# The second layer's gate modulation: from TensorE strips and fp32 rows to sums over k blocks on VectorE and rounded products of ones

### What is the reference?

```python
def adaln(cvec, w, b):
    m = jax.nn.silu(cvec) @ w + b            # w: 1024 x 3072
    return jnp.split(m, 3, axis=-1)

for i in range(DEPTH):                       # DEPTH = 2
    shift, scale, gate = adaln(c, ada_w[i], ada_b[i])
    cshift, cscale, cgate = adaln(c_ctx, ada_w[i], ada_b[i])
    h = rms_norm(x, pre_g[i]) * (1.0 + scale) + shift
    hc = rms_norm(xc, pre_g[i]) * (1.0 + cscale) + cshift
    ...                                      # y: attention and w_out of this layer
    x = x + gate * rms_norm(y, post_g[i])
    if not last:
        xc = xc + cgate * rms_norm(yc, post_g[i])
```

### Which lines change?

The gate weights of the second layer become loads of their own (`ada1g`), placed behind `out0` and behind chunk 2 of `in1`. VectorE multiplies each k block (128 x 512) by a column of `c` and sums eight of them in `gate1`, rounds the sum and its rest into two blocks of `act_hi` and `act_lo`, and TensorE spreads them with two rounded products of `ones`, now behind unit (0, 0) of `out1`. The strips, ScalarE's moves and the fp32 rows are gone for this layer.

```diff
-BESIDE_IN1 = {(0, 0): 4, (1, 1): 5}
-GATE_IN1 = {(1, 0): 0, (2, 2): 1}
+SUMMED_BESIDE1 = {1: range(4, 5), 2: range(5, 6), 3: range(6, 7), 8: range(7, 8)}
...
-            if stage == "in1" and c < 2:
-                plan += both("ada1", 4 + c)
+            if (stage, c) in (("out0", 1), ("in1", 2)):
+                plan += both("ada1g", int(stage == "in1"))
...
-            if stage == "ada0g":
-                emptied[n] = (s_sumused, h + 1)
+            if stage in ("ada0g", "ada1g"):
+                emptied[n] = (s_sumused, h + 1 if stage == "ada0g" else 2 * c + h + 3)
...
+        def gate_parts1(c):
+            return [buf[:, 2 * c:2 * c + 2, XT * P:] for buf in (act_hi, act_lo)]
+
+        def gate_sum1(c):
+            return gate1[:, c * COLS:(c + 1) * COLS]
...
                 if l:
-                    pe.wait_ge(*moved(("ada1", 4 + c, 0)))
+                    pe.wait_ge(s_sumsplit, 2 * XT + c + 1)
                     o = begin(name)
-                    pe.matmul(o, sel[:, s, :], mod_rows(1, 4 + c), start=True, stop=True).then_inc(bank_full(name), 1)
+                    hi, lo = gate_parts1(c)
+                    o2 = o.rearrange("p (a n) -> p a n", a=2)
+                    pe.matmul(o2, ones[:], hi, start=True, stop=False)
+                    pe.matmul(o2, ones[:], lo, start=False, stop=True).then_inc(bank_full(name), 1)
                     return
...
-                if n < len(units) and units[n] in BESIDE_IN1:
-                    for h in range(2):
-                        ada_half("ada1", BESIDE_IN1[units[n]], h)
...
-                if n < len(units) and units[n] in GATE_IN1:
-                    gate_row(1, 0, GATE_IN1[units[n]])
...
             gemm_unit("out1", 0, 0)
+            for c in range(2):
+                gate_row(1, 0, c)
             to_feature("turn_o1", [1], zbuf)
...
-                if n and units1[n - 1] in BESIDE_IN1:
-                    part = BESIDE_IN1[units1[n - 1]]
-                    move(mod_rows(1, part), ("ada1", part, 0))
...
+            def gate_block1(c, k):
+
+                h, kk = divmod(k, HALF_KT)
+                n = load_no[("ada1g", c, h)]
+                if kk == 0:
+                    dve.wait_ge(landed[n % RAW], landed_at[n])
+                w, value, total = raw_view(n)[:, kk, :], cols[:, k:k + 1], gate_sum1(c)
+                dve.wait_ge(*seq.last)
+                done = s_sumused if kk == HALF_KT - 1 else s_v
+                if k:
+                    ins = dve.scalar_tensor_tensor(out=total, in0=w, scalar=value, in1=total, op0=ALU.mult, op1=ALU.add)
+                else:
+                    ins = dve.tensor_scalar(total, w, value, None, ALU.mult)
+                seq.note(ins.then_inc(done, 1), done)
+
+            def gate_hi1(c):
+                dve.wait_ge(*seq.last)
+                hi = gate_parts1(c)[0]
+                total = gate_sum1(c).rearrange("p (a n) -> p a n", a=2)
+                seq.note(dve.tensor_scalar(hi, total, 1.0, None, ALU.mult).then_inc(s_v, 1), s_v)
+
+            def gate_rest1(c):
+                dve.wait_ge(*seq.last)
+                hi, lo = gate_parts1(c)
+                total = gate_sum1(c).rearrange("p (a n) -> p a n", a=2)
+                seq.note(dve.tensor_tensor(lo, total, hi.bitcast(F32), ALU.subtract).then_inc(s_sumsplit, 1), s_sumsplit)
...
             for t in range(XT):
                 post_mean(0, t)
                 residual(0, t)
+                gate_block1(0, t)
                 norm_mean("norm1", t)
+            for k in range(2, KT):
+                gate_block1(0, k)
             for k in FIRST:
                 lo1("norm1", k)
...
-                    elif (c, t) == (1, 1):
-                        gates1(0)
...
+            def unit1_summed(c, t):
+                unit1(c, t)
+                if (c, t) == (2, XT):
+                    for k in range(3):
+                        gate_block1(1, k)
+
             for c in range(3):
-                run_chunk("in1", c, unit1, ahead=4 if c == 1 else 3)
+                run_chunk("in1", c, unit1_summed, ahead=4 if c == 1 else 3)
             for n in (-2, -1):
                 turned_rest1(len(units1) + n)
-            gates1(1)
+            gate_block1(1, 3)
...
+                for k in SUMMED_BESIDE1.get(p, ()):
+                    gate_block1(1, k)
+                if p == 9:
+                    gate_hi1(0)
+                elif p == 10:
+                    gate_rest1(0)
+                elif p == 12:
+                    gate_hi1(1)
+                    gate_rest1(1)
...
             to_feature("turn_o1", [1])
+            gates1(0)
             post_scale(1, 0)
+            gates1(1)
             post_mean(1, 0)
```

More of the change, by code:

```diff
@@ L101, in loads_plan @@
     return plan
-GEMM_CHUNKS = {"ada0": 4, "in0": 8, "ada0g": 2, "ada1": 6, "out0": 2, "in1": 5, "out1": 2, "in2": 6, "out2": 2}
+GEMM_CHUNKS = {"ada0": 4, "in0": 8, "ada0g": 2, "ada1": 4, "ada1g": 2, "out0": 2, "in1": 5, "out1": 2, "in2": 6, "out2": 2}
 def sparse_keys(t):
@@ L231, in banks_plan @@
             put(("turn1", c, t), 2 + t)
-    for c in range(2):
-        put(("ada1", 4 + c, 0), 6 + c)
-    put(("gate1", 0, 0), 6)
     for pair in range(HALF_KT):
@@ L238, in banks_plan @@
         put(("turn1", 2, t), 2 + t)
-    put(("gate1", 0, 1), 7)
     for p in range(XT * HEADS):
@@ L243, in banks_plan @@
         put(("pv1", p), 7)
+    for c in range(2):
+        put(("gate1", 0, c), 6 + c)
     units("in1", range(3, 5))
@@ L483, in half_src @@
                 return [cut(a["ada_w"][0], (4 + c) * COLS, COLS)]
+            if stage == "ada1g":
+                return [cut(a["ada_w"][1], (4 + c) * COLS, COLS)]
             if stage == "ada0":
```

### What did one profiled run look like?

How to read it: one execution, slowest core, us unless ns; L and a number is a source line. 1 busy time by engine, 2 the same in 40 slices (tenths; PEclk the granted TensorE clock), 3 DMA queues, 4 the chain that set the end, 5 groups by cost and what they waited for, 6 DMA issues and landing times.

```text
span 781.2 us, 10963 instructions
## 1 busy us (share of the span) xinstructions
PE 771.8 (99%) x4001; PEld 616.0 (79%) x4001; DVE 550.9 (71%) x988; ACT 395.9 (51%) x752; POOL 41.6 (5%) x54
## 2 busy tenths in 40 slices
PE   8999999999999999999999999999999999999998
PEld 5668777887777888867788888788788888888886
DVE  3356999797768868599767666998968554565553
ACT  4462323327788765475656656725444443443441
POOL 0020000000001010112100002200010000000000
PEclk9999999999999999999999999999999999999999
DMA  9995663344000075339222045963225745665621
GB/s 324 356 367 194 216 215 121 112 146 163 1 1 1 1 277 207 101 121 351 74 92 100 5 154 171 377 223 108 87 67 196 264 167 162 196 212 185 200 69 55
DMA packets 75576, 125.76 MB, mean 161 GB/s; under 512 B 2842, under 2 KB 36972, under 8 KB 75396
## 3 DMA queue, kind: packets, MB, share of 16 engines
q1 hardware_dynamic: 74576, 123.00, 45.8%
q10 hardware_dynamic: 532, 1.21, 0.5%
q0 software_dynamic: 416, 0.85, 0.4%
HBM read 123.99 MB, written 1.06 MB: 160 GB/s over the span
## 4 chain that ended last, share of the span: by engine, by line
PE 90%; DVE 3%; ACT 3%; DMA 1%; issue 1%; SPq 0%; POOL 0%; ACTq 0%; DVEq 0%
PE psum L869 18%; PE psum L871 17%; PE psum L870 16%; PE psum L858 4%; PE psum L859 4%; PE psum L860 4%; PE psum L1052 3%; PE psum L1077 3%; PE psum L977 3%; PE psum L1373 3%; PE psum L1371 3%; PE psum L1372 3%; PE psum L891 2%; PE psum L1150 2%; DMA raw<-in_a_w_in 1%
## 5 line engine op out<-in xcount | busy, mean ns | idle before, releaser
L870 PE MATMUL psum<-w_lo,act_hi 128*128 128x512 f32 (+1 forms) x624 | 242.0, 388 | 0.0
L869 PE MATMUL psum<-w_hi,act_hi 128*128 128x512 f32 (+1 forms) x584 | 237.5, 407 | 2.2 <-DVE act_lo L2173 2.0
L871 PE MATMUL psum<-w_hi,act_lo 128*128 128x512 f32 (+1 forms) x584 | 226.9, 389 | 0.0
L1992 DVE TENSOR_TENSOR w_lo<-raw,w_hi 128x2048 fp32r<-128x2048 f32 (+1 forms) x68 | 153.2, 2260 | 62.6 <-ACT w_hi L1410 62.5
L1410 ACT ACTIVATE w_hi<-raw 128x2048 fp32r<-128x2048 f32 (+1 forms) x72 | 136.2, 1895 | 70.6 <-PE psum L871 31.1
L869 PEld LDWEIGHTS psum<-w_hi,act_hi 128*128 128x128 f32 x584 | 109.6, 188 | 38.6 <-issue 14.4
L870 PEld LDWEIGHTS psum<-w_lo,act_hi 128*128 128x128 f32 x624 | 117.5, 188 | 20.5 <-issue 0.5
L871 PEld LDWEIGHTS psum<-w_hi,act_lo 128*128 128x128 f32 x584 | 109.6, 188 | 23.5
L1961 POOL TENSOR_TENSOR rstd<-ms,half_neg 128x1 f32<-128x1 f32 (+3 forms) x38 | 35.7, 940 | 523.3 <-DVE ms L2033 523.3
L858 PE MATMUL psum<-act_hi,w_hi 128*128 128x512 f32 x128 | 50.8, 397 | 0.0
L859 PE MATMUL psum<-act_lo,w_hi 128*128 128x512 f32 x128 | 49.9, 390 | 0.0
(11 more groups left out here) (292 smaller groups left out, 1133.5 us busy)
## 6 DMA issues: line engine op xcount, KB each, us to landing
raw<-in_a_w_in SPq DMA_DIRECT2D x16, 1024.0 KB, 8.7
raw<-in_ada_w SPq DMA_DIRECT2D x14, 1024.0 KB, 5.3
raw<-in_w_out SPq DMA_DIRECT2D x12, 1024.0 KB, 5.3
raw<-in_w_gate SPq DMA_DIRECT2D x22, 512.0 KB, 4.1
raw<-in_w_up SPq DMA_DIRECT2D x22, 512.0 KB, 5.1
raw<-in_w_down SPq DMA_DIRECT2D x11, 1024.0 KB, 4.9
raw<-in_b_w_in SPq DMA_DIRECT2D x10, 1024.0 KB, 7.5
raw<-in_w_in SPq DMA_DIRECT2D x10, 1024.0 KB, 5.9
```

What stands on the lines that cost most here:

```text
L869: pe.matmul(oh, x_hi, hi, start=(k == 0), stop=False)
L870: pe.matmul(o[:, 0:n], x_hi, lo, start=False, stop=False)
L871: mm = pe.matmul(oh, x_lo, hi, start=False, stop=(k == KT - 1))
L1992: ins = dve.tensor_tensor(rest, weights, hi.bitcast(F32), ALU.subtract)
```

### How long did it take before?

| what | value |
|---|---|
| time, median of 3 runs | 783.16 us (782.99 to 783.17) |
| profiled execution, span from first to last instruction | 781.2 us |
| PE busy | 771.8 us, 99% of the span |
| DVE busy | 550.9 us, 71% |
| ACT busy | 395.9 us, 51% |
| granted TensorE clock, mean over the span | 1.000 |
| chain that ended last, PE's share | 90% |

### Did it help?

About level: a run takes 0.31% more time than it did.

The changed kernel takes 785.11 us (median of 5 runs, 784.98 to 786.72) against 783.16 us before (5 runs, 782.99 to 783.19): 0.3% slower, ratio 1.0031 with a 95% interval of 1.0019 to 1.0043. The forecast was 779.3 us.

A forecast was written before the change was run, and what follows sets the result against it. TensorE was taken to bound the kernel where the change acts: 5.5 us removed and 0.9 us added, net 4.6 us less. With 0.7 us more waiting, 783.2 - 4.6 + 0.7 = 779.3 us, between 777.8 and 781.8.

The forecast's parts named there:

- The step that failed: Second layer's input product: TensorE, 99% busy and back to back, bounds the kernel, so removed work shortens time; 5.5 us removed.
- The strongest way to the other side: Late chunk and sums push the features back by over 5 us, TensorE waits: 785 us; 0.05 for slower by over 0.2%.
- The sums ahead of the features: Norm between the layers: six sums, 4.5 us or a little more, fit barely where VectorE idles 5.35 us.
- The late load: First input chunk loads behind the gate's loads; its rounding and rest slip about 1.4 us, TensorE waits 0.7 us more.
- The four new products of ones: Four rounded products added on TensorE, starting 0.23 us apart as in the first layer's gate: 0.9 us.
- One term: VectorE's new work, some 14 us, lands mostly in idle time; only the attention step with rounding and rest may overrun.

### Why was the prediction wrong?

**The cause.** The change took 5.5 us of work off TensorE, 4.6 us of it in a stretch of the input product whose pace VectorE set, and those 4.6 us turned into waits. What it added then made the kernel slower. From 333.24 to 373.58 us VectorE had been busy 39.05 of 40.34 us in the kernel before. With the strips gone TensorE waits 1.70 us there for a rotation that frees a PSUM bank, and 2.67 us for the rest of the next weights: 4.4 us, nearly all of the 4.6 us that had gone into the two strips (1.92 us each) and the first row (about 0.8 us by the starts of the products around it). The unit behind the long wait starts 2.43 us after VectorE has begun that rest, in the changed kernel and in the kernel before alike. Two runs show that this is the cause. The kernel before with strips and rows cut to 64 of 512 columns, and nothing added, starts that unit at the same place (59.83 against 59.85 us behind the first product of ones of the first layer), and was not faster beyond its interval (ratio 1.0003, 0.9994 to 1.0012; 0.6 us by its runs at full clock). The changed kernel with shorter rotations on VectorE gained 2.6 us without any change on TensorE.

**The step that failed** was the first: TensorE is busy 99% of the span and stands back to back in this input product, so what leaves it shortens the time. Back to back is not the same as setting the pace. The view of waits showed no wait of TensorE there, but only because the strips filled the time. The row that would have raised the question is VectorE's busy share in the same stretch, 97%; beside TensorE's 99% it does not settle which of the two sets the pace, the run with the strips cut does. The Trainium skill says in "Perfetto Trace Analysis", section "Optimization Strategy", that the most-contended engine may change over the regimes of a kernel; this trace agrees, with 71% for VectorE over the span and 97% in this stretch.

The strongest way to the other side that the prediction named gave 785 us, and 785.11 us was measured. That is luck: its way was that the late chunk and the sums push the features back by more than 5 us, and the features came 1.13 us late, all of it from the late chunk.

**The sums ahead of the features fit**, as the prediction said: six of them took 4.78 us in VectorE's idle time of 5.35 us, and the next operation still waited 0.53 us for ScalarE. Cutting them to 32 of 512 columns brought nothing (785.0 and 785.62 us at full clock).

**The late load was right in kind and too small in size.** It was to move the rest of the first chunk by 1.4 us and to cost TensorE 0.7 us. It moved it by 1.14 us, and the serial VectorE work behind it had none of the slack that the prediction put down: the last norm transposes came 1.13 us late. With the chunk loaded first again the unit behind the long wait came 1.1 us earlier.

**The four new products of ones** cost the 0.9 us that was put down for them. They stand in the output product, where the gap between the kernels grows by just that, from 0.83 us at the first scores to 1.70 us.

**One term was put at nothing.** The prediction let most of VectorE's new work land in idle time. Three k blocks of the gate's second half, one product and two sums, stand behind the third unit of `in1` chunk 2 (chunks count from 0). There VectorE had idled 2.29 us until ScalarE's rounding (`w_hi`) ended. Before and after:

```profile
389.67 2.29 DVE L1992 TENSOR_TENSOR w_lo<-raw,w_hi 128x2048 fp32r<-128x2048 f32 x1 [2.29 <-ACT w_hi L1410]
...
388.52 0.49 DVE L2435 TENSOR_SCALAR kT<-raw,cols 128x512 f32<-128x512 f32 x1
389.05 1.54 DVE L2433 SCALAR_TENSOR_TENSOR kT<-raw,cols,kT 128x512 f32<-128x512 f32 x2
390.50 2.29 DVE L1994 TENSOR_TENSOR w_lo<-raw,w_hi 128x2048 fp32r<-128x2048 f32 x1
```

VectorE came there 1.04 us later than before, the rounding only 0.08 us later, so that some 1.3 us were left for 2.03 us of work. The rest, and with it a turn (transposes of queries and keys), came 0.8 us later. In the run with only the load order undone this wait of TensorE stayed (0.76 us); in the run with the three k blocks cut short as well it was gone.

**The sum as it came out**, from the timelines: +1.1 us late load, nothing from the strips and the first row (the gap to the kernel before is 1.13 us ahead of them and 1.14 us at the unit behind the long wait), -0.2 us between 377 and 384 us, which no run was made to explain, -0.9 us for the second row (there TensorE was the pace, and the gap falls from 0.94 to 0.08 us), +0.8 us sums ahead of the rest, +0.9 us products: +1.7 us, the growth of the span from 781.2 to 782.9 us. Without late load and the sums in the way the kernel is level with the one before (783.5 us at full clock against 783.4 us), not 4.6 us faster.

### What carries over to other kernels?

Before counting an engine's saved time as a gain, look at the other engines' busy time in the same few tens of microseconds: where a second engine is at 97% there, as here, some of the first one's work may be filler, and taking it out then makes a wait. In this kernel, moving work from TensorE to VectorE would pay only from a stretch that TensorE paces into one where VectorE idles, and what it does to the order of loads must be priced against the engine that has no slack. To find out ahead of a rewrite, shorten the work in place, leaving all else, and time that: here it would have shown at once that some 0.6 us was to be had.

### What did the runs show of the hardware?

A wait of 2 to 2.7 us on TensorE could cost more than itself. In some executions the granted clock fell around the end of the long wait, or up to 1.2 us behind it, from 1.00 to 0.50, the lower of its two levels (2.4 and 1.2 GHz), for about 3 us, and the products started 0.43 us apart instead of 0.23 us. The windows of the run with six sums cut short (columns as above; the clock is the third number from the end):

```profile
362.80:365.40 2.60, 0.01 (x1) 0.00 (x0) 2.60 (x3) 2.35 (x4) 0.00 (x0) 0.97 1.04 378
365.40:366.00 0.60, 0.56 (x2) 0.50 (x2) 0.60 (x1) 0.00 (x0) 0.00 (x0) 0.50 1.03 399
366.00:367.00 1.00, 1.00 (x4) 0.81 (x3) 1.00 (x1) 0.00 (x0) 0.00 (x0) 0.50 0.77 293
367.00:368.00 1.00, 1.00 (x4) 0.81 (x3) 0.90 (x3) 0.00 (x0) 0.36 (x1) 0.50 0.00 0
368.00:369.00 1.00, 1.00 (x4) 0.77 (x4) 0.86 (x3) 0.77 (x1) 0.56 (x2) 0.67 0.00 0
369.00:370.00 1.00, 1.00 (x6) 0.79 (x5) 1.00 (x3) 1.00 (x2) 0.64 (x1) 1.00 0.00 0
```

Here TensorE did nothing for 2.60 us before the fall, and worked without a gap before the clock rose. In two other profiles (the kernel before with strips and rows cut short, and the changed kernel with late load and three sums undone) it had waited 2.06 and 2.66 us and worked again for about 1.2 us when the clock fell. From the first product behind the wait to the first scores it took 33.04 us here and 31.51 us in the changed kernel's profiled execution, where the clock stayed up: 1.5 us, which is about the distance between the two groups of the changed kernel's runs (785.0 and 786.7 us). The mean clock was 0.998 or less in 2 of 5 runs of the changed kernel and in 6 of 10, 6 of 7, 4 of 6 and 6 of 10 of the four variants whose profiles show a wait of 2.1 to 2.7 us, but in none of the 10 runs with short rotations, whose longest wait there is 0.92 us, and in 1 of the 37 runs of the kernel before that went with them; that kernel has no such wait in this stretch. The profiles of these four variants all show a fall within 1.2 us of the wait's end; in the executions without a profile it is not known where the clock fell, and the profile with the first `in1` chunk loaded first again has another fall, near 11 us. The Trainium skill ("TensorE: Matmul & The Clock Gate", Part 1: The HAM clock gate) names these two levels and says that idling lowers the clock; the windows agree, with 1.00 and 0.50. Why it falls in some executions of one kernel and not in others was not tried.
